# Norms that only standardise x, with gain and bias applied as the turned x leaves PSUM

### Which function is being tuned?

```python
def layer_norm(x, g, b):
    mu = x.mean(-1, keepdims=True)
    var = jnp.square(x - mu).mean(-1, keepdims=True)
    return (x - mu) * lax.rsqrt(var + 1e-5) * g + b

for i in range(2):                                   # M0 E0 M1 E1
    o = concat([token_mixer(i, x @ w_in[i]), cross_attention(x, mem, w_kv[i])]) @ w_out[i]
    x = layer_norm(ALPHA * x + o, ln1_g[i], ln1_b[i])
    # sigmoid router: one of 4 groups, then 2 of its 4 experts; 16 experts of width 512
    x = layer_norm(ALPHA * x + grouped_moe(x, router_w, router_b, ...), ln2_g[i], ln2_b[i])

x = layer_norm(ALPHA * x + even_mixer(x, ...), ln_gain[0, 0], ln_bias[0, 0])   # M2
x = layer_norm(ALPHA * x + swiglu(x, ...), ln_gain[0, 1], ln_bias[0, 1])       # F
x = layer_norm(ALPHA * x + mla_mixer(x, ...), ln_gain[1, 0], ln_bias[1, 0])    # M3
# softmax over the top 2 of 8 logits x @ router_w; 8 experts of width 2816
x = layer_norm(ALPHA * x + moe_swiglu(x, ...), ln_gain[1, 1], ln_bias[1, 1])   # E2
```

### What does the change do?

The first seven norms now only subtract the mean and multiply by the reciprocal deviation, in one pass. The turned x gets gain and bias as it leaves PSUM, where a feature is a partition: four operations of 128x256 on ScalarE (scale and bias per partition) and four on VectorE. The gain and bias by feature come by two more small loads per norm into new columns of `B.small`. x itself gets gain and bias later, by two passes per tile on VectorE (`dve_gain_bias`): at the head of the router, in the second unit of F, and after one of the first pieces of each mixer. The last norm is as before. The halves of x are made one tile at a time inside the router, and the first gather takes all high halves ahead of the low ones (in both kinds of routed phase; the wide one is shown). The fillers at the choice go from 5 to 1, and those before a turn from 7 to 5 and from 6 to 3. In the wide phase the list of overflowing places is made one block of weights later, and ScalarE waits for it one step later. A square root on a constant is put at the end of each phase on ScalarE, so that its function table is loaded there.

```diff
@@ -644,6 +645,8 @@
                 dve_down_lo(dve, ph, prev, 0)
                 dve_down_lo(dve, ph, prev, 1)
                 dve_turned(dve, ph, prev)
+            if (i, u) == (None, 1):
+                dve_gain_bias(dve, ph)

         each_unit(dve, ph, step)
...
@@ -760,10 +763,12 @@
     def pe_wide_gather(pe, ph, e, half, bank):

         pe.wait_ge(s.pick, ph.j0 + e + 1)
-        for dc in range(4):
-            k = 4 * half + dc
+        for part, made_ in ((B.xhi, "x_hi"), (B.xlo, "x_lo")):
             for t in range(NT):
-                for part in (B.xhi, B.xlo):
+                if e == 0:
+                    pe.wait_ge(sem(made_), NT * ph.r + t + 1)
+                for dc in range(4):
+                    k = 4 * half + dc
                     mm = pe.matmul(PS[:, bank, dc * P:(dc + 1) * P], part[:, t, k * P:(k + 1) * P], B.Pm[:, t, :],
...
@@ -898,7 +902,7 @@
                 act_wide_block(act, ph, block)
             if not U:
                 act_wide_silu(act, ph, e, n, prev)
-            if i == 0:
+            if i == 1:
                 act.wait_ge(sem("routed"), ph.r + 1)
...
@@ -984,11 +989,11 @@
             if n == 1 and e:
                 dve_wide_y(dve, ph, e - 1)
-            for block in (U + D)[1:] + nG[:1]:
+            for block in (U + D)[1:]:
                 dve_wide_block(dve, ph, block)
             if i == 0:
                 dve_list_overflow(dve, ph)
-            for block in nG[1:2]:
+            for block in nG[:2]:
                 dve_wide_block(dve, ph, block)
...
@@ -1427,7 +1434,7 @@
                                start=(k == 0), stop=(k == KD - 1))
         mm.then_inc(sem("logits"), 1)
-        pe_idle_work(pe, 7, 5)
+        pe_idle_work(pe, 7, 1)
         pe.wait_ge(sem("chosen"), ph.r + 1)
...
@@ -1436,27 +1443,27 @@
         pe.matmul(PS[:, ph.lg_bank + 1, 2 * E:3 * E], ones, M[:, 0, :], start=True, stop=False)
         pe.matmul(PS[:, ph.lg_bank + 1, 2 * E:3 * E], ones, M[:, 1, :], start=False, stop=True).then_inc(sem("counted"), 1)

-    def act_x_halves(act, ph):
-        for t in range(NT):
-            act.wait_ge(s.x_ready, NT * (ph.ln - 1) + t + 1)
-            nc.scalar.copy(B.xhi[:, t, :], B.x[:, t, :]).then_inc(sem("x_hi"), 1)
-        table = ACT.Sigmoid if ph.experts == 16 else ACT.Exp
-        nc.scalar.activation(B.small[:, 152:153], ones[:, 0:1], table)
-
-    def dve_x_halves(dve, ph):
-        for t in range(NT):
-            dve.wait_ge(sem("x_hi"), NT * ph.r + t + 1)
-            nc.vector.tensor_tensor(B.xlo[:, t, :], B.x[:, t, :], B.xhi[:, t, :].bitcast(F32),
-                                    SUB).then_inc(sem("x_lo"), 1)
+    def act_x_half(act, ph, t):
+        act.wait_ge(sem("x_done"), NT * ph.ln - NT + t + 1)
+        nc.scalar.copy(B.xhi[:, t, :], B.x[:, t, :]).then_inc(sem("x_hi"), 1)
+
+    def dve_x_half(dve, ph, t):
+        dve.wait_ge(sem("x_hi"), NT * ph.r + t + 1)
+        nc.vector.tensor_tensor(B.xlo[:, t, :], B.x[:, t, :], B.xhi[:, t, :].bitcast(F32),
+                                SUB).then_inc(sem("x_lo"), 1)

     def act_router(act, ph):
         E = ph.experts
         act.wait_ge(s.xT_ready, ph.n_xT)
+        act_preload(ACT.Sigmoid if isinstance(ph, Packed) else ACT.Exp)
+        act_x_half(act, ph, 0)
         if isinstance(ph, Packed):
             act.wait_ge(sem("logits"), ph.r + 1)
             nc.scalar.activation(B.rt[:, 1, 0:NT * E], PS[:, ph.lg_bank, 0:NT * E],
                                  ACT.Sigmoid).then_inc(sem("sig"), 1)
+            act_x_half(act, ph, 1)
             return
+        act_x_half(act, ph, 1)
         early = slab_blocks(ph, 0, 0, 0) + slab_blocks(ph, 0, 0, 1)[:2]
...
@@ -1521,15 +1529,18 @@
         lk(v.tensor_reduce(c2(3), r3(12), X, ADD))
         lk(v.reciprocal(c2(3), c2(3)))
+        dve_x_half(dve, ph, 0)
         dve.wait_ge(sem("counted"), ph.r + 1)
         lk(v.scalar_tensor_tensor(out=r(13), in0=PS[:, ph.lg_bank + 1, 0:N], scalar=1.0, in1=r(0), op0=ADD, op1=MUL))
         lk(v.tensor_scalar(B.posm[:, :, 0:E], r3(13), 1.0, None, SUB))
         if isinstance(ph, Packed):
             dve_pair_pick(dve, ph, 0)
+            dve_x_half(dve, ph, 1)
             for kg in range(2):
                 dve_block(dve, ph, 0, 0, kg)
         else:
             dve_wide_pick(dve, ph, 0)
+            dve_x_half(dve, ph, 1)
             for block in slab_blocks(ph, 0, 0, 0)[:2]:
...
@@ -1794,12 +1805,37 @@
             nc.vector.scalar_tensor_tensor(out=x[:, t, :], in0=x[:, t, :], scalar=B.small[:, 44 + t:45 + t],
                                            in1=bias, op0=MUL, op1=ADD).then_inc(done, 1)

+    def gain_column(q, k):
+        return B.small[:, 160 + 8 * q + k:161 + 8 * q + k]
+
     def dve_layer_norm(dve, n, ln, from_part):

         dve_moments(dve, n, B.x, 512, 2, from_part)
-        dve.wait_ge(sem("gb_in"), 32 * ln)
-        dve_normalise(dve, n, B.x, B.gb[:, 0, :], B.gb[:, 1, :], s.x_ready)
+        if ln == len(phases):
+            dve.wait_ge(sem("gb_in"), 64 * ln)
+            dve_normalise(dve, n, B.x, B.gb[:, 0, :], B.gb[:, 1, :], s.x_ready)
+            dve.wait_ge(s.x_ready, NT * ln)
+            return
+        dve.wait_ge(sem("std"), n + 1)
+        link(dve, "dve_chain", nc.vector.reciprocal(B.small[:, 44:46], B.small[:, 44:46]))
+        for t in range(NT):
+            nc.vector.tensor_scalar(B.x[:, t, :], B.x[:, t, :], B.small[:, 40 + 2 * t:41 + 2 * t],
+                                    B.small[:, 44 + t:45 + t], SUB, MUL).then_inc(s.x_ready, 1)
         dve.wait_ge(s.x_ready, NT * ln)
+
+    def dve_gain_bias(dve, ph):
+
+        if not ph.ln:
+            return
+        dve.wait_ge(sem("gb_in"), 64 * ph.ln)
+        dve.wait_ge(sem("x_turned"), ph.ln + 1)
+        for t in range(NT):
+            link(dve, "dve_chain", nc.vector.tensor_tensor(B.x[:, t, :], B.x[:, t, :], B.gb[:, 0, :], MUL))
+            nc.vector.tensor_tensor(B.x[:, t, :], B.x[:, t, :], B.gb[:, 1, :], ADD).then_inc(sem("x_done"), 1)
+        dve.wait_ge(sem("x_done"), NT * ph.ln)
+
+    def act_preload(function):
+        nc.scalar.activation(B.small[:, 152:153], ones[:, 0:1], function)

     def pe_idle_work(pe, bank, count):
...
@@ -1809,9 +1845,9 @@
     def pe_before_turn(pe, ph):

         if not isinstance(ph, Mixer):
-            pe_idle_work(pe, 0, 7)
+            pe_idle_work(pe, 0, 5)
         else:
-            pe_idle_work(pe, 0 if ph.kind == "even" else piece_bank(ph, len(ph.pieces)), 6)
+            pe_idle_work(pe, 0 if ph.kind == "even" else piece_bank(ph, len(ph.pieces)), 3)

     def turn_x(n):
...
@@ -1829,11 +1865,25 @@

         def act(act_):
             act_.wait_ge(sem("x_turned"), n + 1)
-            nc.scalar.copy(B.xT[:, 0:4, :], PS[:, 0:2, :].rearrange("p b (k c) -> p (b k) c", c=S)).then_inc(s.xT_ready, 1)
+            if n == 0:
+                nc.scalar.copy(B.xT[:, 0:4, :], PS[:, 0:2, :].rearrange("p b (k c) -> p (b k) c", c=S)).then_inc(s.xT_ready, 1)
+                return
+            act_.wait_ge(sem("gb_in"), 64 * n)
+            for k in range(4):
+                ins = nc.scalar.activation(B.xT[:, k, :], PS[:, k // 2, (k % 2) * S:(k % 2 + 1) * S], ACT.Identity,
+                                           scale=gain_column(0, k), bias=gain_column(1, k))
+            ins.then_inc(s.xT_ready, 1)

         def dve(dve_):
             dve_.wait_ge(sem("x_turned"), n + 1)
-            nc.vector.tensor_copy(B.xT[:, 4:8, :], PS[:, 2:4, :].rearrange("p b (k c) -> p (b k) c", c=S)).then_inc(s.xT_ready, 1)
+            if n == 0:
+                nc.vector.tensor_copy(B.xT[:, 4:8, :], PS[:, 2:4, :].rearrange("p b (k c) -> p (b k) c", c=S)).then_inc(s.xT_ready, 1)
+                return
+            dve_.wait_ge(sem("gb_in"), 64 * n)
+            for k in range(4, 8):
+                ins = nc.vector.tensor_scalar(B.xT[:, k, :], PS[:, k // 2, (k % 2) * S:(k % 2 + 1) * S],
+                                              gain_column(0, k), gain_column(1, k), MUL, ADD)
+            ins.then_inc(s.xT_ready, 1)

         return pe, act, dve
...
@@ -2249,6 +2300,7 @@
             dve_piece(dve_, ph, 2)
             dve_take(dve_, ph, 0, lambda b0, b1: V.tensor_copy(kT[:, 2:4, :], two(b1)))
             dve_take(dve_, ph, 1, lambda b0, b1: V.tensor_copy(vm[:, 1, :], b1))
+            dve_gain_bias(dve_, ph)
             if not sgu:
...
@@ -2981,7 +3035,8 @@
     def pool_gain_bias(pool, ph):

         if ph.ln:
-            pool.wait_ge(s.x_ready, NT * ph.ln)
+            pool.wait_ge(sem("x_done"), NT * ph.ln)
+            pool.wait_ge(s.xT_ready, 2 * (ph.ln + 1))
         if isinstance(ph, Packed):

             pool.wait_ge(*used(ph, ph.experts - 3, 1, 3))
...
@@ -2990,6 +3045,9 @@
             pool.wait_ge(s.gu_used, 4 * (ph.g0 + ph.units * ph.runs))
         for q in range(2):
             pool.dma_start(B.gb[:, q, :], ph.gb[q].to_broadcast([P, D])).then_inc(sem("gb_in"), 16)
+            with nc.allow_non_contiguous_dma("gain and bias by feature"):
```

(21 more changed lines are left out.)

### What did one profiled run look like?

How to read it: one execution, slowest core, us unless ns; L and a number is a source line. 1 busy time by engine, 2 the same in 40 slices (tenths; PEclk the granted TensorE clock), 3 DMA queues, 4 the chain that set the end, 5 groups by cost and what they waited for, 6 DMA issues and landing times. The chain is left out here.

```text
span 2414.0 us, 29268 instructions
## 1 busy us (share of the span) xinstructions
PE 2247.2 (93%) x11144; PEld 1822.3 (75%) x11144; DVE 1800.2 (75%) x2132; ACT 1479.8 (61%) x1840; POOL 21.0 (1%) x38
## 2 busy tenths in 40 slices
PE   7889999798899997997999698999999999999996
PEld 5767888677678885865887466788888888888885
DVE  2568999636789996656554565898888988989897
ACT  2438888424488884432443253787787777777774
POOL 0000000000000000000000000000000000000000
PEclk9979999899899998999999798999999999999998
DMA  8259999544599985415562106898999989999892
GB/s 262 89 205 364 356 350 346 176 139 137 198 354 350 357 313 171 153 36 201 171 218 93 57 1 226 298 385 324 389 329 336 384 324 366 353 335 384 325 362 88
DMA packets 314767, 621.80 MB, mean 258 GB/s; under 512 B 12908, under 2 KB 107852, under 8 KB 314624
## 3 DMA queue, kind: packets, MB, share of 16 engines
q1 hardware_dynamic: 310560, 607.38, 70.3%
q0 software_dynamic: 3632, 12.26, 1.5%
q10 hardware_dynamic: 432, 0.23, 0.0%
HBM read 618.77 MB, written 1.06 MB: 257 GB/s over the span
## 5 line engine op out<-in xcount | busy, mean ns | idle before, releaser
L923 DVE TENSOR_TENSOR block_lo<-gu_raw,block_hi 128x1024 fp32r<-128x1024 f32 x396 | 468.6, 1219 | 62.3 <-ACT block_hi L836 55.4
L836 ACT CAST block_hi<-gu_raw 128x1024 fp32r<-128x1024 f32 x396 | 410.6, 1052 | 78.8 <-PE ps L732 40.2
L732 PE MATMUL ps<-block_hi,xe_hi 128*128 128x512 f32 x792 | 315.3, 398 | 0.6 <-DVE xe_lo L948 0.6
L732 PE MATMUL ps<-block_hi,xe_lo 128*128 128x512 f32 x792 | 310.5, 392 | 0.0
L732 PE MATMUL ps<-block_lo,xe_hi 128*128 128x512 f32 x792 | 309.9, 391 | 0.0
L1310 DVE TENSOR_TENSOR block_lo<-gu_raw,block_hi 128x1024 fp32r<-128x1024 f32 x256 | 298.4, 1217 | 9.5 <-ACT block_hi L1199 7.8
L923 DVE TENSOR_TENSOR block_lo<-dn_raw,block_hi 128x1024 fp32r<-128x1024 f32 x198 | 235.2, 1222 | 40.2 <-ACT block_hi L836 36.6
L1199 ACT CAST block_hi<-gu_raw 128x1024 fp32r<-128x1024 f32 x256 | 252.4, 1049 | 10.8 <-PE ps L1061 9.5
L836 ACT CAST block_hi<-dn_raw 128x1024 fp32r<-128x1024 f32 x198 | 203.9, 1049 | 39.5 <-PE ps L732 37.0
L1061 PE MATMUL ps<-block_hi,pair_x 128*128 128x512 f32 x512 | 205.9, 402 | 0.0
L1061 PE MATMUL ps<-block_lo,pair_x 128*128 128x512 f32 x512 | 202.2, 395 | 0.0
(11 more groups left out here) (417 smaller groups left out, 4118.5 us busy)
## 6 DMA issues: line engine op xcount, KB each, us to landing
gu_raw<-moe_w_gate SPq DMA_DIRECT2D x99, 1024.0 KB, 8.5
gu_raw<-moe_w_up SPq DMA_DIRECT2D x99, 1024.0 KB, 8.4
dn_raw<-moe_w_down SPq DMA_DIRECT2D x99, 1024.0 KB, 9.1
gu_raw<-w_gate SPq DMA_DIRECT2D x64, 1024.0 KB, 7.3
gu_raw<-w_up SPq DMA_DIRECT2D x64, 1024.0 KB, 7.4
dn_raw<-w_down SPq DMA_DIRECT2D x64, 1024.0 KB, 7.3
gu_raw<-even_w_in SPq DMA_DIRECT2D x12, 1024.0 KB, 10.8
gu_raw<-ffn_w_gate SPq DMA_DIRECT2D x11, 1024.0 KB, 5.4
```

Of the source, the lines that this page charges most:

```text
L732: mm = pe.matmul(PS[:, part, :], (B.xehi, B.xelo)[pa][e % 2][:, k, :], (B.whi, B.wlo)[pw][:, b, (k % 2) * 512:(k % 2 + 1) * 512], start=(k ...
L836: nc.scalar.copy(B.whi[:, wide_buffer(ph, block), :], src).then_inc(s.dn_hi if block[2] == 2 else s.gu_hi, 1)
L923: nc.vector.tensor_tensor(B.wlo[:, b, :], wide_raw(ph, *block)[0], B.whi[:, b, :].bitcast(F32), SUB).then_inc(s.dn_lo if block[2] == 2 els ...
```

### How long did it take before?

| | before |
|---|---|
| median of three executions | 2415.93 us |
| the profiled execution, its span | 2415.83 us, 2414.0 us |
| TensorE matmul busy | 2247.2 us (93%) |
| VectorE busy | 1800.2 us (75%) |
| ScalarE busy | 1479.8 us (61%) |
| mean granted TensorE clock | 0.957 of full |
| DMA | 621.80 MB, 258 GB/s |

### Did it help?

Run time went down by 0.59%.

The changed kernel takes 2402.41 us, the median of 6 executions (2396.40 to 2404.75), against 2415.60 (2411.16 to 2418.36, 6 executions) before: a ratio of 0.9941, with a 95% interval of 0.9925 to 0.9958. It is faster by 0.6%. The six executions fall into two groups, two at 2396.4 and 2396.8 us and four at 2402.1 to 2404.8, so the span of one phase in one profiled execution can be some us off what another execution of the same kernel would show.

The account below looks back on a forecast made before the run. The bound was the serial chain at seven norms, TensorE having only filler while VectorE writes x twice. Terms 7.6 + 3 + 6 + 1.5 - 3 gave some 15 us, 13 expected to remain: 2403 us, 2392 to 2413.

Parts of the forecast that it names:

- The norm: Between phases, one pass over x fewer: net 1.9 us at each of four plain boundaries, 3.0 us at the three routers.
- The late passes: Gain and bias on VectorE, 4.9 us per phase: hidden beside the logits, may cost 3 us in all in the mixers.
- The filler at the wide choice: Wide phase: filler held TensorE until 1491.3, choice made by 1487.7; cutting four fifths of it gives 3.4 us more.
- The list: Wide phase, 10 us from 1510, TensorE busy for only 5.03: making the list one block later gives 1.5 us.
- The packed phases: Two packed phases: 2.4 us of halves return later on VectorE, less 0.8 of idleness; 1.5 us left each.
- The rival, a lower clock: Less filler keeps the clock low for 3 us more work at each of seven boundaries: 2421 us; chance of slower 0.05.

Follow-up runs that it names:

- E2: Not a run: the wide routed phase, the last of the three with a router; 926.1 us in the changed kernel, 8.5 us shorter than before.
- E0: Not a run: the first of the two packed routed phases; 335.7 us in the changed kernel, 3.5 us shorter than before.
- E1: Not a run: the second of the two packed routed phases; 340.4 us in the changed kernel, 2.0 us longer than before.

### Why the prediction came true, and which of its steps did not

The forecast was 2403 us (2392 to 2413) and the kernel takes 2402.41, 0.9941 (0.9925 to 0.9958) of before. The direction and the mechanism at the norms were right. That the total came out to within 1 us was luck: the terms of the sum were mis-sized in both directions. Gains of 18.1 us were counted, of which 5 were to be lost again; the traces show some 24 us gained (18.5 up to the first products behind the norms, 5.8 by the moved list), of which 11 were lost again.

**The main cause.** Between the last product of a phase and the first of the next, VectorE used to pass twice over x (2.47 and 2.48 us) before x could be turned. Now it passes once (1.54 us), and nothing but the turn stands ahead of the copy out of PSUM. At all seven boundaries the turn starts 1.51 us after the norm's last step on the moments instead of 4.13, and over the seven the way to the next product is 18.5 us shorter. With all of that, and the choice of experts left as before, the kernel took 2402.01 us, 0.9944 (0.9925 to 0.9963) of before, so this part alone brings about the whole gain. It holds what was changed around the norms too: the fillers cut ahead of a turn were not run apart, but TensorE stood idle for at least 1.93 us before each turn in both kernels, so they were not in the way. The choice changed alone gave 0.9981 (0.9973 to 0.9990), through the moved list.

**The norm: right, with two errors that offset each other.** The forecast was 1.9 us at a boundary into a plain phase and 3.0 at a router. Measured are 1.9, 1.8 and 1.7 us at M2, F and M3, and 3.3 at each router. The passes over x save more than was thought, 2.6 us up to the turn and not 2.2: one tile takes 0.81 us with two scalars per partition against 1.28 with a second tensor. Leaving PSUM costs more, 1.90 us in four pieces (0.54 each on VectorE, 0.56 on ScalarE) against one copy of 1.22, so 0.7 and not 0.2 to 0.4. M1 gained 3.2 and not 1.9: there the next product waits for a load that is issued when x is ready, not for the copy. On the first of these the Trainium skill, page "VectorE: DVE Perf Modes", section "Mode 2×_2P — use both read ports for one tensor", says that a float32 tensor_scalar with both ends in SBUF runs at twice the rate and an operation on two tensors does not, nor anything that reads PSUM; the trace agrees in direction, 0.81 us against 1.28.

**The late passes: mis-sized.** They were to cost 3 us in the mixers. Left out in the mixers and F, the kernel took 2403.46 us, 0.9957 (0.9942 to 0.9971) of before: they cost nothing that shows.

**The filler at the wide choice: this step failed.** It was to give 3.4 us. With the list of overflowing places still made early, the counts' first product starts 2.8 us sooner with one filler than with five (14.0 us after the norm's step and not 16.8), but the gather's last product starts at 24.0 us against 23.9, and E2 lasts 931.9 us with either. The clock took the lead back: for the 20 us behind the logits it stood at 0.50 with one filler (its lower level, 1.2 GHz), and at 0.80 and 0.54 with five. With the list in its new place five fillers were not run.

**The list: far too small.** It was put at 1.5 us. It is worth 5.8: put back alone, it lengthens E2 from 926.1 to 931.9 us and takes the kernel to 2408.40 us, 0.9966 (0.9954 to 0.9978) of before. In four kernels with the list later E2 lasts 924.3 to 926.1 us, in two with it in the old place 931.9. The forecast looked at VectorE only; the greater part was ScalarE, which stood for 4.55 us until the list was ready with four blocks of weights still to round. TensorE stood for 4.97 us, and then worked at the lower clock.

**The packed phases: half right.** 1.5 us each were forecast, as the halves of x come back on VectorE behind the choice. That they come back shows: of the lead at the counts' first product (5.6 us in E0, 3.6 in E1) 2.2 us are gone in both when VectorE begins the list, about 1.0 of them in the count products, which ran at the lower clock. But E0 had that larger lead, as its first 10 us ran at a clock of 0.90 instead of 0.74, and got 3.5 us shorter. E1 got 2.0 us longer, as its end ran at a clock of 0.76 and 0.55 for 10 us where it had been at 1.00.

**The rival, a lower clock, came true in part.** It was thought of as a cost of fewer fillers, 3 us at each of seven boundaries, and the kernel would have been slower. The clock did fall behind the choices, from 0.58 and 0.76 to 0.50 in E0. But with five fillers at the two packed choices it rose to 0.76 and 0.58 there, and E0 lasted 335.6 us instead of 335.7, since VectorE's chain ends last there. What E1, M2 and F lost, the 7 us that they had gained at their starts and 3.5 more, fell together with a lower clock in each (0.92, 0.93 and 0.96 instead of 0.94, 0.95 and 0.98), though in E1 some 2 of the 5 us went at the router, where VectorE now also makes the halves. What sets the clock's course is not shown. With 15 tiny copies, 2.8 us, put in at the end of M0, later phases without any edit changed by -2.2 to +4.4 us in the profiled execution. But F and M3 also changed by -3.3 and -2.5 us between the traces of two kernels that are the same up to E2, so the delay need not be the cause; the whole kernel took 2408.07 us with it, 0.9965 (0.9951 to 0.9979) of before, which doesn't differ clearly from the delay alone. The Trainium skill, page "TensorE: Matmul & The Clock Gate", section "What's actually happening", says that the interval over which activity is judged runs freely and isn't set anew by the kernel; phases that change with no edit fit with that, but no run here shows the intervals themselves.

**What stays open.** Why some 11 us were lost is argued from the clock in single profiled executions, and no run shows what decides it. With five fillers at the packed choices the kernel took 2394.83 us, 0.9919 (0.9903 to 0.9934) of before, lower than the whole change, though the intervals overlap. Its gain lies in F and M3, not in E0 and E1, and F (206.7 us) and M3 (134.1) are as short in a kernel with one filler at each choice, so it isn't told apart whether the fillers brought it.

### What carries over to other kernels?

On a serial stretch in which TensorE waits, move work that scales a row of features to where the features are partitions, and let what the residual needs follow behind the next product; it was free here even at 4.9 us per phase. When a small table is built between blocks of a pipeline, look for every engine that waits for it, not only for the one that builds it. In a kernel with idle stretches, the same instructions in one phase differed by up to 3.3 us between two traces, together with the clock: judge an edit by the phase in which it lies and by several kernels or executions, and don't explain what an unedited phase does in one trace.

### What was not expected of the hardware?

- Two kernels that are the same up to E2 had F at 206.7 and 210.0 us, with a granted clock of 0.98 and 0.96, and M3 at 134.2 and 136.7 us.
- A standardising pass with two scalars per partition took 0.81 us per 128x1024 tile of float32 in SBUF, one with a scalar and a second tensor 1.28.
- A clock of 0.50 instead of 0.76 for 10 us behind the router of a packed phase cost nothing, as VectorE's chain ended last; TensorE was busy for only 5.13 of them.
